# Squares, V copies and softmax products on ScalarE, one sum on TensorE, and the attention half first in two groups of the output projection

### What does this kernel compute?

```python
hn = rms_norm(x, norm1_g)
bg, cg, xc, q, k, v = split(hn @ w_in)            # 2048 -> 3 x 1024, 1024, 256, 256
u  = cg * xc
yc = bg * conv3(u)                                # short convolution, 1024 features
ao = attention(rope(q), rope(k), v, sinks)        # window 128, 16 heads, 4 kv heads, 1024 features
h1 = x + concat(rms_norm(yc, conv_g), rms_norm(ao, attn_g)) @ w_out
h2 = h1 + (silu(hn2 @ w_gate) * (hn2 @ w_up)) @ w_down      # hn2 = rms_norm(h1, norm2_g), 5632 wide
y  = rms_norm(h2, final_norm_g)
```

### What does the change do?

Four things. (1) The squares for the first norm go to ACT: `square_window(c)` squares the 128 window columns of four k tiles in place, and `square_block(c)` squares 512 columns of the untransposed rows `x_blk` with ACT's accumulator, so that DVE only adds four numbers. PE's `sum_squares` now sums the window over 16 k tiles itself. (2) ACT copies V at n = 11, and makes the softmax products at n = 27 and 28, eight of 128x192, from the inverted sums that DVE makes at n = 26 and 27. (3) ACT squares `yc` and `ao`. (4) In the output projection groups 0 and 1 are done attention half first (`OUT_ORDER`; the weights are laid out in that order on the host), and with it the second convolution half, both roots, the transposes of b and the first residual move by a unit or two.

```diff
+OUT_ORDER = ((0, 0), (0, 1), (1, 0), (1, 1), (0, 2), (0, 3), (1, 2), (1, 3),
+             (2, 0), (2, 1), (2, 2), (2, 3), (3, 0), (3, 1), (3, 2), (3, 3))
...
@@ PE, sum_squares, behind unit 4
-                pe.wait_ge(s.x_summed, 1)
-                mm(ss1_ps[0], x_ss[:, 0:WINDOW], ones[:, :], start=True, stop=True)
-                mm(ss1_ps[1], x_ss[:, WINDOW:XCOL], ones[:, :], start=True, stop=True).then_inc(s.ss1_done, 1)
+                for k in range(KT):
+                    if k % UK == 0:
+                        pe.wait_ge(s.x_squared, k // UK + 1)
+                    done = mm(ss1_ps, x_t[:, k, 0:WINDOW], ones[:, :], start=k == 0, stop=k == KT - 1)
+                done.then_inc(s.ss1_done, 1)
...
@@ PE, output projection
+            for i, (c, q) in enumerate(OUT_ORDER):
+                n = U_OUT + i
...
+                if (c, q) == (0, 2):
+                    pe.wait_ge(s.u_placed, 4)
+                if q == 0 and c >= 2:
+                    pe.wait_ge(s.h1_made, 2 * (c - 2) + 2)
...
-                    if n == 36:
-                        turn_b(1)
-                        pe.wait_ge(s.ao_copied, 2)
-                        pe.wait_ge(s.ao_squared, 1)
-                        feature_sum(ssa_ps, 0, s.ssa_done)
-                    if n == 40:
-                        pe.wait_ge(s.yc_squared, 2)
-                        feature_sum(ssc_ps, CT, s.ssc_done)
+                if n == 37:
+                    turn_b(1)
+                if n == 38:
+                    pe.wait_ge(s.ao_copied, 2)
+                    pe.wait_ge(s.ao_squared, 1)
+                    feature_sum(ssa_ps, 0, s.ssa_done)
+                if n == 41:
+                    pe.wait_ge(s.yc_squared, 2)
+                    feature_sum(ssc_ps, CT, s.ssc_done)
...
@@ ACT
+            def square_window(c):
+
+                four = x_t[:, UK * c:UK * c + UK, 0:WINDOW]
+                act.wait_ge(s.x_lo, UK * c + UK)
+                act.activation(four, four, ACT.Square).then_inc(s.x_squared, 1)
+
+            def square_block(c):
+
+                act.wait_ge(s.pads_zeroed, 5)
+                act.wait_ge(s.x_copied, c + 1)
+                if c:
+                    act.wait_ge(s.x_blk_squared, c)
+                square(x_blk[:, chunk(c)], 12 + c, BLK, s.x_blk_squared, dump[:, :])
+
+            def copy_values():
+
+                act.wait_ge(s.k_roped, 4)
+                for b, rows in enumerate((P, BLK)):
+                    act.activation(v[0:rows, b, :], kv_ps[b][:, KV_DIM:2 * KV_DIM], ACT.Copy,
+                                   scale=rstd[0:rows, b:b + 1]).then_inc(s.v_made, 1)
+
+            def probs(half):
+
+                act.wait_ge(s.inv_sum_made, half + 1)
+                for c in range(N_KV * half, N_KV * half + N_KV):
+                    e = score[:, c // HP, c % HP, :]
+                    act.activation(e, e, ACT.Copy, scale=stat[:, 4, c:c + 1]).then_inc(s.prob_made, 1)
...
+            def square_attention():
+                act.activation(squares[:, 0:CT, :], ao[:, :, :], ACT.Square).then_inc(s.ao_squared, 1)
+
+            def square_conv(h):
+                act.activation(squares[:, CT + UK * h:CT + UK * h + UK, :], yc[:, UK * h:UK * h + UK, :], ACT.Square
+                               ).then_inc(s.yc_squared, 1)
...
-                for c, at in enumerate((1, 2, 4, 6)):
+                for c, (at, at_win, at_blk) in enumerate(((1, 2, 2), (2, 3, 3), (4, 4, 5), (5, 5, 6))):
                     if n == at:
                         copy_x(c)
+                    if n == at_win:
+                        square_window(c)
+                    if n == at_blk:
+                        square_block(c)
...
+                if n == 27:
+                    probs(0)
                 if n == 28:
+                    probs(1)
                     copy_sample_probs()
...
                 if n == 35:
                     conv_hi(0)
+                    square_conv(0)
                 if n == 36:
+                    square_attention()
                     place_u(1)
...
-                if n == 39:
+                if n == 40:
                     conv_hi(1)
+                    square_conv(1)
+                if n == 41:
                     act.wait_ge(s.ssa_done, 1)
                     root(2, ssa_ps, ATTN, s.roota_made)
-                if n == 42:
+                if n == 43:
                     act.wait_ge(s.ssc_done, 1)
                     root(3, ssc_ps, CONV, s.rootc_made)
...
@@ DVE
-                dve.reciprocal(stat[:, 4, cols], stat[:, 4, cols]).then_inc(s.dve_step, step.up())
-                settle()
-                for g in range(HP * half, HP * half + HP):
-                    p = score[:, g, :, :]
-                    dve.tensor_tensor(p, p, stat[:, 4, HP * g:HP * g + HP].unsqueeze(2).to_broadcast([P, HP, KEYS]),
-                                      ALU.mult).then_inc(s.prob_made, 1)
+                dve.reciprocal(stat[:, 4, cols], stat[:, 4, cols]).then_inc(s.inv_sum_made, 1)
...
-                dve.wait_ge(s.unit_done, U_OUT + UK * (c + 1))
+                dve.wait_ge(s.unit_done, U_OUT + OUT_ORDER.index((c, UK - 1)) + 1)
...
                 if n == 39:
                     conv_output(1)
+                if n == 40:
                     conv_lo(1)
-                if n == 43:
+                if n == 44:
                     dve.wait_ge(s.roota_made, 1)
                     dve.wait_ge(s.rootc_made, 1)
                     inverse(2)
                     inverse(3)
-                for c, (at, at_lo) in enumerate(((43, 49), (46, 51), (50, 53), (53, 55))):
+                for c, (at, at_lo) in enumerate(((44, 49), (46, 51), (50, 53), (53, 55))):
```

More of the change, by code:

```diff
@@ L334, in build @@
         g_ps = [bank[4 + c][0:BLK, :] for c in range(N_OUT)]
-        ss1_ps = [bank[4][:, 0:1], bank[4][0:BLK, 1:2]]
+        ss1_ps = bank[4][:, 0:1]
         kt_win_ps = bank[4][:, 0:2 * P].rearrange("p (i n) -> p i n", n=P)
@@ L598, in _ @@
                     turn_u(1)
[L601 to L611, removed]
-                    if n == 36:
-                        turn_b(1)
-                        pe.wait_ge(s.ao_copied, 2)
-                        pe.wait_ge(s.ao_squared, 1)
-                        feature_sum(ssa_ps, 0, s.ssa_done)
-                    if n == 40:
-                        pe.wait_ge(s.yc_squared, 2)
-                        feature_sum(ssc_ps, CT, s.ssc_done)
[L620 to L625, removed]
+            for i, (c, q) in enumerate(OUT_ORDER):
+                n = U_OUT + i
+                if n == U_OUT:
+                    pe.wait_ge(s.yc_made, 2)
+                if (c, q) == (0, 2):
+                    pe.wait_ge(s.u_placed, 4)
+                if q == 0 and c >= 2:
+                    pe.wait_ge(s.h1_made, 2 * (c - 2) + 2)
+                unit(n, [(out_ps[c][q // 2], all_cols)], mo_hi, mo_lo, UK * q, q % 2 == 0, q % 2 == 1,
+                     ready=s.mo_lo if c == 0 else None)
+                if n == 37:
[7 more added lines that the diff above has]
+                    feature_sum(ssc_ps, CT, s.ssc_done)
+                if n == 45:
+                    turn_h1(0)
+                if n == 48:
+                    turn_h1(1)
+                if n == 50:
+                    turn_h1(2)
             for r in range(FF_ROUNDS):
@@ L820, in _ @@
                     act.wait_ge(s.ss1_done, 1)
-                    root(0, ss1_ps[0], D_MODEL, s.root1_made, P)
-                    root(1, ss1_ps[1], D_MODEL, s.root1_made)
+                    root(0, ss1_ps, D_MODEL, s.root1_made, P)
+                    act.wait_ge(s.x_blk_summed, 1)
+                    root(1, ss[0:BLK, 0:1], D_MODEL, s.root1_made)
+                if n == 11:
+                    copy_values()
                 if n == 11:
@@ L956, in keys_values @@
                 for b, (rows, cos, sin) in enumerate(((P, COS_W, SIN_W), (BLK, COS_B, SIN_B))):
-                    dve.tensor_scalar(v[0:rows, b, :], kv_ps[b][:, KV_DIM:2 * KV_DIM], rstd[0:rows, b:b + 1], None,
-                                      ALU.mult).then_inc(s.v_made, 1)
                     rope(k_r[0:rows, b, :], kv_ps[b][:, 0:KV_DIM], rows, N_KV, b, cos, sin, s.k_roped)
@@ L1033, in maxima, with inverse_sums @@
                 dve.tensor_tensor(stat[:, 3, cols], sink, top, ALU.subtract).then_inc(s.neg_max_made, 1)
-            def probs(half):
+            def inverse_sums(half):
                 cols = slice(N_KV * half, N_KV * half + N_KV)
@@ L1098, in _ @@
                 lo(n)
-                if n == KT // UK:
-                    dve.wait_ge(s.x_squared, KT // UK)
-                    dve.tensor_reduce(x_ss[:, :], x_t[:, :, :].rearrange("p k n -> p n k"), AX.X, ALU.add
-                                      ).then_inc(s.x_summed, 1)
+                if n == 6:
+                    dve.wait_ge(s.x_blk_squared, N_OUT)
+                    total(0, 12, s.x_blk_summed)
                 if n == 7:
@@ L1225, in _ @@
                     lo(n)
```

(12 more changed lines are left out.)

20 lines of the change are left out of this document (7 added, 13 removed).

### Where does the old version spend its time?

One profiled execution on the slowest core, in us unless ns is written; L12 is line 12 of the kernel. 1 busy time (PEld: TensorE's weight loads), 2 busy tenths in 40 slices (PEclk: granted clock), 3 DMA queues, 4 the chain that ended last, 5 costly groups with the idle time before them and its releaser, 6 DMA issues.

```text
span 612.2 us, 7889 instructions; the slowest of 8 cores (609.4 to 612.2 us)
## 1 busy us (share of the span) xinstructions
PE 562.4 (92%) x2498; PEld 328.0 (54%) x2498; DVE 455.1 (74%) x351; ACT 402.0 (66%) x344; POOL 471.5 (77%) x217
## 2 busy tenths in 40 slices
PE   5797999899799999999999999998998999999894
PEld 3564555565466556655655555554554555555452
DVE  3799998988779989986566666666666666666674
ACT  4755667858668787776666665666666666666671
POOL 2664653786799569998888988988888888888880
PEclk9799999899999999999999999999999999999998
DMA  8999999999989999999999999999999999999971
GB/s 228 329 338 331 334 319 335 340 335 323 331 260 338 336 343 336 336 335 339 333 338 338 347 335 325 345 338 336 340 344 333 337 340 335 342 338 339 340 235 36
DMA packets 29860, 196.81 MB, mean 321 GB/s; under 512 B 3636, under 2 KB 4318, under 8 KB 6652
## 3 DMA queue, kind: packets, MB, share of 16 engines
q1 hardware_dynamic: 29150, 195.32, 95.1%
q0 software_dynamic: 304, 0.69, 0.3%
q10 hardware_dynamic: 366, 0.31, 0.3%
HBM read 195.08 MB, written 1.21 MB: 321 GB/s over the span
## 4 chain that ended last, share of the span: by engine, by line
PE 39%; DMA 37%; DVE 12%; ACT 5%; issue 5%; SPq 0%; DVEq 0%; ACTq 0%
DMA raw<-w_ff_in 19%; DMA raw<-w_down_in 16%; PE bank L431 13%; PE bank L433 12%; PE bank L432 12%; DVE w_lo L913 7%; ACT w_hi L677 4%; DMA raw<-w_in_in 2%; DVE mo_lo L931 1%; DVE rot L942 1%; PE bank L439 1%; ACT mo_hi L692 0%; DVE score L1045 0%; DVE score L1021 0%; DVE stat L1027 0%
## 5 line engine op out<-in xcount | busy, mean ns | idle before, releaser
L1195 POOL TENSOR_TENSOR w_lo<-raw,w_hi 128x384 fp32r<-128x384 f32 (+1 forms) x182 | 441.1, 2432 | 120.5 <-ACT w_hi L677 111.5
L913 DVE TENSOR_TENSOR w_lo<-raw,w_hi 128x1664 fp32r<-128x1664 f32 x181 | 370.9, 2064 | 131.9 <-ACT w_hi L677 130.9
L677 ACT ACTIVATE w_hi<-raw 128x2048 fp32r<-128x2048 f32 x181 | 345.9, 1917 | 147.0 <-DMA raw<-w_ff_in 66.8
L431 PE MATMUL bank<-w_hi,hn_hi 128*67 128x512 f32 x352 | 139.2, 395 | 6.3 <-DVE w_lo L913 6.0
L433 PE MATMUL bank<-w_hi,hn_lo 128*67 128x512 f32 x352 | 138.3, 393 | 0.0
L432 PE MATMUL bank<-w_lo,hn_hi 128*67 128x512 f32 x352 | 138.3, 393 | 0.0
L431 PE MATMUL bank<-w_hi,x_hi 128*67 128x512 f32 (+1 forms) x160 | 66.7, 417 | 12.5 <-DVE w_lo L913 11.6
L431 PE MATMUL bank<-w_hi,f_hi 128*67 128x512 f32 x176 | 70.1, 398 | 6.1 <-DVE w_lo L913 5.8
L431 PEld LDWEIGHTS bank<-w_hi,hn_hi 128*67 128x67 f32 x352 | 48.3, 137 | 47.7 <-issue 18.7
L433 PE MATMUL bank<-w_hi,f_lo 128*67 128x512 f32 x176 | 69.3, 394 | 0.0
L432 PE MATMUL bank<-w_lo,f_hi 128*67 128x512 f32 x176 | 69.2, 393 | 0.0
(11 more groups left out here) (162 smaller groups left out, 322.3 us busy)
## 6 DMA issues: line engine op xcount, KB each, us to landing
raw<-w_ff_in SPq DMA_DIRECT2D x88, 1024.0 KB, 22.9
raw<-w_down_in SPq DMA_DIRECT2D x42, 1024.0 KB, 24.0
raw<-w_in_in SPq DMA_DIRECT2D x35, 1024.0 KB, 19.6
raw<-w_out_in SPq DMA_DIRECT2D x16, 1024.0 KB, 11.5
raw<-w_down_in SPq DMA_DIRECT2D x8, 256.0 KB, 21.2
x_t<-x_t_in SPq DMA_DIRECT2D x4, 390.0 KB, 11.9
raw<-w_in_in SPq DMA_DIRECT2D x4, 256.0 KB, 6.7
y_out<-x_blk SPq DMA_DIRECT2D x1, 325.0 KB
```

Source lines behind the costliest of these rows:

```text
L431: mm(out, hi, w[0], start=first and k == 0, stop=False)
L677: act.activation(w_hi[:, n % SPLIT, :], raw[:, n % RAW, :], ACT.Copy).then_inc(s.hi_made, 1)
L913: dve.tensor_tensor(w_lo[:, n % RAW, 0:N_DVE], raw[:, n % RAW, 0:N_DVE], w_hi[:, n % SPLIT, 0:N_DVE].bitcast(F32), ALU.subtract).then_inc( ...
L1195: pool.tensor_tensor(w_lo[:, n % RAW, cols], raw[:, n % RAW, cols], w_hi[:, n % SPLIT, cols].bitcast(F32), ALU.subtract).then_inc(s.lo_poo ...
```

### How long did it take before?

| | us |
|---|---|
| median of three runs | 616.83 (609.90 to 617.81) |
| time of the profiled execution | 613.74 |
| its span, slowest core (7) | 612.2 |
| spans of the eight cores | 609.4 to 612.2 |

### What did the forecast say?

The weight stream was taken to set the time, stalling when PE falls behind. PE's terms sum to -4.6 us, taken as -3.4 us of time: 610.3 us profiled, 613.4 median, so 612.0 was forecast between them, range 606.0 to 619.0.

### Faster or slower?

New time over old: 0.991, so faster.

| | before | after |
|---|---|---|
| median | 616.37 us (609.83 to 628.80, 21 runs) | 614.52 us (606.97 to 633.79, 21 runs) |
| ratio, 95% interval | | 0.991 (0.9882 to 0.9939) |
| the same, measured a second time | | 0.9943 (0.9903 to 0.9982) |

614.52 us stands 2.5 us over the forecast of 612.0 and inside 606 to 619, and the change is within 2%. That difference, -1.9 us with a standard error of 0.2, is the finest measure there is here; the forecast came from -3.4.

What follows compares the result with a forecast made beforehand.

Steps and rivals of the forecast that it cites:

- sum of -4.6 us on PE's line: PE up to unit 44: softmax -2.0, unit 40's wait -1.9, clock -1.7, unit 44's wait +1.0 us.
- The start costs nothing: Units 1 to 8: work moved to ACT and PE's longer sum were taken as 0 us on the time.
- The cover: Start: a full weight queue, 21.8 us at 92 us, hides gains or losses up to about 10 us.
- Softmax, -2.0 on PE's line: Units 26 to 29: DVE loses four multiplies, so PE's 1.97 us wait ahead of unit 28 goes whole.
- Squares, 0: Mixers' outputs: squares move from POOL to ACT's idle time; worth 0 to 0.5 us, taken as 0.
- Order, -1.9 - 1.7 + 1.0: Output projection: unit 40's wait goes (-1.9 us), slow clock behind it goes (-1.7), unit 44 waits for DVE's residual (+1.0).
- From PE's line to the time: 140 to 190 us: earlier PE refills the weight queue, recovering four fifths of 4.2 us, -3.4 us.
- The factor: Four fifths of core 7's 4.2 us stream loss over 140 to 190 us was taken as recovered.
- the ceiling: Stream loss over 140 to 190 us: 4.2 us is the most the change can give core 7.
- A (not PE's doing): Stall at 140 to 190 us mostly uneven queues and stores: 612.7 us profiled, 614 to 616 median; chance 0.20.
- B (unit 44): Unit 44's wait for the residual replaces unit 40's: 617.7 us profiled, 620 median; chance 0.10.
- C (only one part pays): ACT's softmax products delay units 28 to 30; only the order pays, -2.6 us on PE: 613 us median; chance 0.20.

Runs made afterwards that it cites:

- e7: Kernel before with the feature sum behind unit 36 done five times over, holding PE back: ratio 1.0084, span 608.6 us against 606.7.
- e8: e4 with the feature sum behind unit 38 done five times over, holding PE back: ratio 0.9938, span 607.2 us.
- e1: Kernel before with only the first norm's squares and V's copies on ACT and the 16-matmul sum on PE: ratio 0.9957, span 606.7 us.
- e2: Kernel before with only the softmax products on ACT: ratio 0.9976, span 603.9 us against 606.7.
- e5: Kernel before run again, unchanged: ratio 0.9973, span 606.7 us, first SiLU of the FFN at 215.6 us.
- e3: Kernel before with only the mixers' squares on ACT and the output projection's new order: ratio 1.0016, span 607.0 us.
- e10: Kernel after with the output projection's first two groups back in their old order: ratio 0.9941, span 604.3 us against 604.7.
- e12: Kernel after with only POOL's second convolution moved, from unit 37 to 36: ratio 0.9987, span 604.3 us.
- e4: Kernel after with both POOL convolutions moved, from units 27 and 37 to 28 and 36: ratio 0.9967, span 604.4 us.
- e11: Kernel before with twelve one-column fp32 matmuls filling PE's wait ahead of unit 28: ratio 1.0004, span 606.2 us.

### Why was the prediction right or wrong, step by step?

The time is inside the range, but the range is 13 us wide, and all the kernels here but e7 and e8 span 603.9 to 607.0 us. Of the sum of -4.6 us on PE's line, -2.6 didn't come. That 1.9 us of the forecast 3.4 came all the same rests on the softmax part, which alone gave 2.8 us for the 2.0 put down for it; that it gave more than its share is luck.

**The start costs nothing: right**, by e1. Its largest term was mis-sized. The sum on PE was put at 2.2 us and took 3.69, and the clock fell behind it:

```profile
41.21 3.69 PE L472 MATMUL bank<-ones,x_t 128*128 128x1 f32 x32
...
45.23 0.63 PE L435 MATMUL bank<-w_lo,x_hi 128*67 128x512 f32 x1
```

The price per record came from a feature sum, 67 ns, whose weights have 67 columns; these have 128, and a record takes 115 ns. The Trainium skill (TensorE: Matmul & The Clock Gate, LDWEIGHTS (loading the stationary operand)) says that loading the weights takes time by their columns alone, about P/1.2 ns; an estimate by that figure gives 3.4 us for 32 records of 128 columns, near the 3.69 here. The cover held: a queue of seven units hid it.

**Softmax, -2.0 on PE's line: right in size, wrong in its mechanism.** "The wait goes whole" failed. It was for two engines, and the second stood right behind the first: POOL, with 6.5 us of convolution ahead of its split, released the last k tile. 2.25 us for DVE became 1.70 for POOL on four of e2's six undisturbed cores (0.18 and none on the other two, where PE came later, its clock having fallen before). What paid was that the wait got shorter by 0.6 us or more, and that no core's clock fell in unit 28, where five of eight had fallen before; e2's PE reached the FFN 2.4 us sooner than e5's. ACT's eight products took 3.0 us of the 3.6 allowed, and were covered, as taken.

**Squares, 0: not shown alone**, only together with the order (e3).

**Order, -1.9 - 1.7 + 1.0: this step failed.** The wait at unit 40 did go, and unit 44's new wait was 0.97 us against 1.0 forecast. But the sum left out that unit 38, which PE now reached 4.3 us sooner, still came behind POOL's second convolution in POOL's own queue. Before, POOL's split behind it ended shortly after PE got there, and 0.57 us of wait was all that showed. The 3.1 us and a clock at 0.50 to 0.66 took back both terms: in place of -2.6 the span changed by +0.3 (e3 against before) and +0.5 us (after against e10), each with a standard error of 0.2 to 0.25. With the wait at unit 38 taken away (e12) PE's line does gain 4.3 us, but the time only 0.4. The prediction named ACT's and DVE's queues around the moved units and only the splits of POOL's, which it should have read row by row.

**From PE's line to the time: one for one, but only as far as 2.5 us.** PE's line gained 2.1 us (first SiLU 215.64 to 213.58), not 4.6, and the time followed by 1.9. The factor was a little low, the ceiling far too high: 4.2 us was to be had by the rate over 140 to 190 us, and e4 and e12, with 331 to 338 GB/s there, got 2.3 to 2.4. Why the rest doesn't arrive isn't settled: in e4 the last SiLU comes 0.9 us later than in e2, although both move 339 to 340 GB/s from 190 to 450 us.

**The rivals.** A (not PE's doing) falls: e7 and e8 deepen the dip and lengthen the time by holding PE alone. B (unit 44) falls as placed, at 0.97 us and no clock fall, though a new wait did take the place of the old one, six units sooner and on another engine. C (only one part pays) came true the other way round: the softmax pays, the order doesn't.

**The signs that were named.** 325 GB/s or more over 140 to 190 us: cores 0, 1 and 6 had 326, 340 and 333, the other undisturbed ones 313 to 321. No stretch under 300: 287 on core 7, 210 on core 5. Landing not under 10 us: down to 6.7 (loads issued from 175 to 185 us). ACT's idle time much below 5.79: 4.53. Each missed on core 7, and each in the same direction, as the order's failed step would have it. The spans of the cores closer together: wider, 602.5 to 606.8 us on the undisturbed ones against 609.4 to 612.2 before. No 1.9 us wait ahead of units 28 and 40: right in the letter, with the waits for POOL in their place. No added table load: right.

### What carries over to other kernels?

When work is taken off the engine that a wait names, look in the same trace at every other engine that hands over parts of the same unit, and at what stands ahead of that part in its queue: it is the next to be waited for. When units are put in another order, walk each queue through the moved units, also of engines whose code the change doesn't touch. And before summing gains on an engine that feeds a saturated stream, ask how much of the stream's loss there is to give back: here four versions with very different PE timelines ended within 0.5 us of one another.

### What was unexpected of the hardware?

- Runs of one-column matmuls didn't keep the clock up here. Behind the 32 records of the start (no idle time before or within) the granted clock went to 0.50 on cores 6 and 7, and not on core 1; on core 1 of e11 it fell behind 24 records and 0.86 us of idle time, as behind 2.27 us of idle time in the kernel before. In e8 it fell to 0.50 within 80 such records in a row, and a feature sum took 1.95 us instead of 1.08.
- A wait of some 2 us ahead of unit 28 didn't always bring the fall: in the kernel before the unit ran at 0.63 us a matmul on core 1 (2.27 us of wait) and at 0.40 on core 7 (1.97 us), whose clock had fallen at unit 24, four units earlier.
- Three of POOL's convolution products took 3.46 us at 113.64 and 5.12 us at 150.39, and in the kernel before 1.82 us at 151.34; a sum of the same shape took 2.23 or 0.75 us. The half as a whole was steadier: 6.5, 6.6 and 6.3 us, and 5.8 for the first half in the kernel before.
